# Key and value units and forget gates of a hybrid attention layer: plain fp32 products in place of split ones

## The chip, the cores and the metric

The kernel runs on all 8 cores of one Trainium2 chip. Each core has a matrix engine (PE, with its weight loads shown as PEld), a vector engine (DVE), a scalar engine (ACT), GpSimd (POOL) and a queue engine (SP) that issues DMAs, and an on-chip memory that DMAs fill from the main memory. The time of a run is that of its slowest core, in device microseconds (us); lower is better.

## The reference

One decoder layer for 256 tokens of width 2048, all in fp32. With `h = rms_norm(x)`:

```python
proj = h @ w_in      # q_a k_a v_a z_a f_a q_b k_b v_b z_b g_a g_b
log_f = log_sigmoid(f_a + b_forget)                       # 8 heads
y_a = forgetting_attention(q_a, k_a, v_a, log_f) * silu(z_a) @ w_o_fox
y_b = sliding_window_sink_attention(rope(q_b), rope(k_b), v_b, sinks) * silu(z_b) @ w_o_swa
out = (sigmoid(g_a) * y_a + sigmoid(g_b) * y_b) @ w_out
x = x + rms_norm(out)
x = x + sigmoid(x @ w_ple_gate) * (p @ w_ple)
```

The forgetting attention has 8 heads of 128, the windowed one 16 query heads of 64 on 2 key and value heads. Queries, gates and outputs are needed for a core's own tokens alone; keys, values and forget gates are needed for all 256.

## The kernel before

**Work of a core.** Four groups of two cores: a group owns 64 tokens (`OWN`), and the two cores of it differ in the order of the features and in which half of the output columns they make. A core reads nearly all weights, 123 units of 128 x 2048 fp32 (1 MB each), in one fixed order (`UNITS`), through a ring `w_st` of ten slots (`RING`). SP issues unit u when unit u - 10 is done (`unit_done`, lines 379 to 386). Each unit has its own landing semaphore count.

**Light units** (105 of them: queries, gates, output projections) hold the 64 own tokens stationary and stream weights 512 columns wide. `paired` (line 861) runs two such blocks beside each other in the two halves of the array, in plain fp32. In the profile an fp32 matmul has two records; those of reduced fp32 (`F32R`, rounded operands) have one.

**Heavy units** (18: `kb`, `vb`, eight `ka`, and eight for the four `va`) need all 256 tokens. They stand at fixed places among the light ones (`HEAVY`): units 1, 5, 9, 13, 18, 19, 25, 30, 37, 38, 44, 50, 56, 57, 63, 69, 76, 77. `ka`, `kb`, `vb` hold 128 weight columns stationary and stream the 256 tokens `hT`; `va` holds 128 tokens stationary and streams 256 weight columns. Both make 16 products of 128 x 128 by 256 columns per unit. Each product is made of three reduced matmuls, high by high, high by low and low by high:

```python
pe.matmul(out_, lhs[0], rhs[0], start=start, stop=False)
pe.matmul(out_, lhs[0], rhs[1], start=False, stop=False)
return pe.matmul(out_, lhs[1], rhs[0], start=False, stop=stop)
```

**Splits.** For these, ACT copies each quarter of a heavy unit into a rounded `w_hi` (line 470, two buffers), and DVE writes the remainder, `w_st - w_hi`, over the weights' slot as `w_lo` (line 617). Both start two units ahead (`LEAD`). PE waits for each quarter (`piece_ready`). The tokens times their gain are split likewise at the start, in 16 steps on ACT (line 591) and DVE (line 831) for the 192 others, and in one each for the own ones (lines 596, 840). The forget gates (`f_gates`, line 1053, once, behind unit 6) use 16 columns, high and low halves of their 8 weight columns, against high and low tokens: 32 reduced matmuls; `f_turn` adds the halves with a small folding matrix `f_fold` while it turns them.

**Order.** `AFTER` lists the tasks (evacuations, turns, scores, softmax steps) that every engine does behind each unit; each engine runs its list in order. DVE's masks (lines 622 to 627) are behind unit 3 on its list and ahead of the split of unit 5, `ka` 0. At the end, light units alone follow from unit 78 on.

Of the kernel before, what the change touches and what calls it, by code (L numbers as in the profile page):

```python
# [8 lines left out]
F32R = mybir.dt.float32r  # L9
# [8 lines left out]
P = 128  # L18
# [18 lines left out]
N = 512  # L37
# [19 lines left out]
SPLIT = ("kb", "vb", "ka", "va")  # L57
SK = UNIT // N
# [32 lines left out]
PARTS = 2  # L91
LEAD = 2
SPLITS = [_u for _u in range(U_END) if UNITS[_u][0] in SPLIT]

# [4 lines left out]
def _place(u, task, n):  # L99
    AFTER.setdefault(u, []).append((task, n))  # L100
# [32 lines left out]
_place(2, "small_split", 0)  # L133
# [53 lines left out]
def build(nc, w_stream, w_f, x_own, x_rest, p_own, small, out):  # L187
# [8 lines left out]
    with ctx:  # L196

        with ExitStack() as loaded:
            w_st = sb("w_st", [P, RING, UNIT], stack=loaded)
        w_lo = sb("w_lo", [P, RING, UNIT], F32R)  # L200
        w_hi = sb("w_hi", [P, PARTS, UNIT], F32R)

# [5 lines left out]
        h_own = sb("h_own", [P, KT, OWN])  # L208
# [15 lines left out]

        hT = sb("hT", [P, KT, 2, SEQ], F32R)
        h_high, h_low = hT[:, :, 0, :], hT[:, :, 1, :]
# [8 lines left out]

        w_f_pair = sb("w_f_pair", [P, KT, 2 * FOX_HEADS], F32R)
        f_fold = sb("f_fold", [2 * FOX_HEADS, FOX_HEADS])
# [10 lines left out]
        f_raw = qaT[0:2 * FOX_HEADS, 0:SEQ // OWN, :].rearrange("p h s -> p (h s)")  # L248
# [40 lines left out]
        hi_ready, lo_ready, unit_done = sem("hi_ready"), sem("lo_ready"), sem("unit_done")  # L289
# [12 lines left out]
        own_ready, own_high = sem("own_ready"), sem("own_high")  # L302
        rest_high, rest_ready = sem("rest_high"), sem("rest_ready")
        small_high, small_ready = sem("small_high"), sem("small_ready")
# [158 lines left out]
        def _(act):  # L463
            def w_high(h):
                u = SPLITS[h]
                if h >= PARTS:
                    act.wait_ge(unit_done, SPLITS[h - PARTS] + 1)
                unit_loaded(act, u, 1)
                for i in range(SK):
                    act.activation(w_hi[:, h % PARTS, piece(i)], w_st[:, u % RING, piece(i)], ACT.Copy).then_inc(hi_ready, 1)  # L470

            def evacuate(what, n):
# [15 lines left out]
                elif what == "ka":  # L488
                    act.wait_ge(rest_ready, KT)
# [53 lines left out]
            def task(what, n):  # L543
# [12 lines left out]
                elif what == "small_split":  # L556
                    act.wait_ge(f_loaded, 32)
                    act.activation(w_f_pair[:, :, 0:FOX_HEADS], w_f_sb[:, :, :], ACT.Copy).then_inc(small_high, 1)
# [3 lines left out]
                elif what == "turn_v":  # L562
                    act.wait_ge(t_done, T_INDEX[what, n] + 1)
                    act.wait_ge(rest_ready, KT)
# [5 lines left out]
                elif what == "f_gates":  # L570
                    act.wait_ge(t_done, T_INDEX[what, n] + 1)
                    act.wait_ge(trig_ready, 1)
                    act.activation(f_raw, t_bank((what, n))[0:2 * FOX_HEADS, 0:SEQ], ACT.Copy).then_inc(t_left((what, n)), 1)
# [15 lines left out]
            def rest_split(half):  # L589
                for k in range(half * KT // 2, (half + 1) * KT // 2):  # L590
                    act.activation(h_high[:, k, OWN:SEQ], xr[:, k, :], ACT.Copy, scale=gain_sb[:, 0, k:k + 1]).then_inc(rest_high, 1)

            act.wait_ge(x_loaded, 16)
            act.activation(own_sq, x_sb, ACT.Square).then_inc(square_ready, 1)
            act.wait_ge(own_ready, 1)
            act.activation(h_high[:, :, 0:OWN], h_own[:, :, :], ACT.Copy).then_inc(own_high, 1)
# [4 lines left out]
            for h in range(len(SPLITS)):  # L601
                if SPLITS[h] < LEAD:
                    w_high(h)
            for u in range(U_END):
                if u + LEAD in SPLITS:
                    w_high(SPLITS.index(u + LEAD))
                for what, n in AFTER.get(u, ()):
                    task(what, n)
# [3 lines left out]
        def _(dve):  # L612
            def w_low(h):
                u = SPLITS[h]
                for i in range(SK):
                    dve.wait_ge(hi_ready, SK * h + i + 1)
                    dve.tensor_tensor(w_lo[:, u % RING, piece(i)], w_st[:, u % RING, piece(i)],  # L617
                                      w_hi[:, h % PARTS, piece(i)].bitcast(F32), ALU.subtract).then_inc(lo_ready, 1)

# [10 lines left out]
            def constants():  # L630
                dve.wait_ge(ident_step, 2)
                dve.tensor_tensor(f_fold[:, :], ident[0:2 * FOX_HEADS, 0:FOX_HEADS], ident[0:2 * FOX_HEADS, FOX_HEADS:2 * FOX_HEADS],
                                  ALU.add).then_inc(const_ready, 1)

# [53 lines left out]
            def row_max(p):  # L688
                dve.wait_ge(scores_done, p + 1)
                dve.wait_ge(masks_ready, 1)  # L690
                if p >= 2:
                    dve.wait_ge(t_done, T_INDEX["probs_t", p - 2] + 1)
                else:
                    dve.wait_ge(rest_ready, KT)
# [27 lines left out]
            def task(what, n):  # L722
# [23 lines left out]
                elif what == "small_split":  # L746
                    dve.wait_ge(small_high, 1)
                    dve.tensor_tensor(w_f_pair[:, :, FOX_HEADS:2 * FOX_HEADS], w_f_sb[:, :, :], w_f_pair[:, :, 0:FOX_HEADS].bitcast(F32),
                                      ALU.subtract).then_inc(small_ready, 1)
# [78 lines left out]
            def rest_split(half):  # L828
                for k in range(half * KT // 2, (half + 1) * KT // 2):
                    dve.wait_ge(rest_high, k + 1)  # L830
                    dve.scalar_tensor_tensor(out=h_low[:, k, OWN:SEQ], in0=xr[:, k, :], scalar=gain_sb[:, 0, k:k + 1],
                                             in1=h_high[:, k, OWN:SEQ].bitcast(F32), op0=ALU.mult,
                                             op1=ALU.subtract).then_inc(rest_ready, 1)

            dve.wait_ge(x_loaded, 16)
            dve.tensor_tensor(h_own[:, :, :], x_sb[:, :, :], gain_sb[:, 0, :].unsqueeze(2).broadcast_to([P, KT, OWN]),
                              ALU.mult).then_inc(own_ready, 1)
            constants()
            dve.wait_ge(own_high, 1)
            dve.tensor_tensor(h_low[:, :, 0:OWN], h_own[:, :, :], h_high[:, :, 0:OWN].bitcast(F32), ALU.subtract).then_inc(own_ready, 1)  # L840
            for half in range(2):
                rest_split(half)
# [3 lines left out]
            for h in range(len(SPLITS)):  # L846
                if SPLITS[h] < LEAD:
                    w_low(h)
            for u in range(U_END):
                for what, n in AFTER.get(u, ()):  # L850
                    task(what, n)
                if u + LEAD in SPLITS:
                    w_low(SPLITS.index(u + LEAD))
# [3 lines left out]
        def _(pe):  # L857
# [6 lines left out]

            def three(out_, lhs, rhs, start, stop):

                pe.matmul(out_, lhs[0], rhs[0], start=start, stop=False)  # L867
                pe.matmul(out_, lhs[0], rhs[1], start=False, stop=False)  # L868
                return pe.matmul(out_, lhs[1], rhs[0], start=False, stop=stop)  # L869

            def parts(h, cols):
                return w_hi[:, h % PARTS, cols], w_lo[:, SPLITS[h] % RING, cols]

            def piece_ready(h, column):
                if column % N == 0:
                    pe.wait_ge(lo_ready, SK * h + column // N + 1)
# [6 lines left out]
            def unit(u):  # L883
# [328 lines left out]
```

## Time and profile before

| | |
|---|---|
| median of 3 runs | 412.39 us (411.5 to 413.64) |
| time of the profiled execution | 413.54 us |
| its span, slowest core (core 3) | 411.5 us |
| spans of the cores | 406.2 to 411.5 us |
| PE / DVE / ACT / POOL busy on core 3 | 346.3 / 100.6 / 94.5 / 30.6 us |
| moved by DMA | 132.08 MB, mean 321 GB/s |

The profile is that of one execution. The span goes from a core's first to its last instruction; the execution's own time also has what lies around it. A busy time is a union of records; PE's overlap, and their ends are modelled. Landing of a DMA is counted from its issue, so it includes the time that it queues behind earlier ones. A wait names the engine and line that released it.

### The profile page before, as it was taken

Reading aid. Unit: us, or ns where it says so; the run is one execution under the profiler, and the core shown is the slowest. Engines: PE = TensorE matmul, PEld = TensorE weight load, DVE = VectorE, ACT = ScalarE, POOL = GpSimd, SP = SyncE. Lnnn points to the kernel's source line nnn. Section 1 sums busy time; section 2 is a strip of 40 time slices with the busy share of each in tenths; the row PEclk is TensorE's granted clock in tenths of the full one; section 3 lists DMA queues with packets and bytes.
Section 4 is the critical chain, followed back from the end, with each engine's and each line's share of the span. In section 5 each row is a group of like instructions: output and inputs, shape, how many; then the busy total and the mean of one; then the engine's idle time right before and its main releaser. Section 6 shows DMA issues by size and latency. Waiting matters only on the chain.

```text
span 411.5 us, 5268 instructions; the slowest of 8 cores (406.2 to 411.5 us)
## 1 busy us (share of the span) xinstructions
PE 346.3 (84%) x2172; PEld 198.8 (48%) x2172; DVE 100.6 (24%) x229; ACT 94.5 (23%) x198; POOL 30.6 (7%) x36
## 2 busy tenths in 40 slices
PE   0296999999999999999999999699667666675886
PEld 0164775495646494737594663493212222131455
DVE  3658044531442511330602020310000110000401
ACT  4723134513331603131503021410100000000101
POOL 2896000000000000000000000000000000000000
PEclk9998999999999999999999999999998999999899
DMA  7999999999999999999999999999999999999971
GB/s 192 321 319 335 342 323 328 334 341 326 346 338 327 329 333 340 333 339 339 331 337 342 327 341 332 335 333 335 340 342 334 337 327 339 334 340 322 335 248 45
DMA packets 19462, 132.08 MB, mean 321 GB/s; under 512 B 2160, under 2 KB 2800, under 8 KB 3952
## 3 DMA queue, kind: packets, MB, share of 16 engines
q1 hardware_dynamic: 19440, 131.76, 95.8%
q8 instruction: 17, 0.28, 0.3%
q14 instruction: 5, 0.04, 0.0%
HBM read 131.49 MB, written 0.26 MB: 320 GB/s over the span
## 4 chain that ended last, share of the span: by engine, by line
PE 57%; DMA 37%; DVE 3%; SPq 1%; ACT 1%; issue 0%; DVEq 0%; ACTq 0%
DMA w_st<-w_stream 37%; PE acc L861 25%; PE acc L867 8%; PE acc L869 8%; PE acc L868 8%; PE sc L975 1%; PE yv L1012 1%; PE tp L953 1%; PE tp L1088 1%; PE tp L1053 1%; DVE window L625 1%; PE sc L985 1%; DVE neg_tri L627 1%; PE yv L1002 1%; DVE w_lo L617 1%; PE sc L988 0%
## 5 line engine op out<-in xcount | busy, mean ns | idle before, releaser
L861 PE MATMUL acc<-w_st,h_own 128*64 128x512 f32 x512 | 120.1, 605 | 1.5 <-DMA w_st<-w_stream 1.5
L861 PEld LDWEIGHTS acc<-w_st,h_own 128*64 128x64 f32 x512 | 33.9, 138 | 60.9 <-issue 59.1
L617 DVE TENSOR_TENSOR w_lo<-w_st,w_hi 128x512 fp32r<-128x512 f32 x72 | 46.4, 706 | 42.3 <-ACT w_hi L470 42.3
L867 PE MATMUL acc<-hT,w_hi 128*128 128x256 f32 x160 | 46.6, 291 | 4.9 <-DVE w_lo L617 4.9
L470 ACT ACTIVATE w_hi<-w_st 128x512 fp32r<-128x512 f32 x72 | 39.4, 619 | 35.3 <-DMA w_st<-w_stream 35.2
L861 PE MATMUL acc<-w_st,gates 128*64 128x512 f32 x128 | 31.0, 601 | 18.3 <-DMA w_st<-w_stream 18.3
L869 PE MATMUL acc<-hT,w_lo 128*128 128x256 f32 x160 | 45.5, 284 | 0.0
L868 PE MATMUL acc<-hT,w_hi 128*128 128x256 f32 x160 | 45.4, 284 | 0.0
L861 PE MATMUL acc<-w_st,yT 128*64 128x512 f32 x128 | 32.5, 630 | 13.0 <-DMA w_st<-w_stream 12.9
L867 PE MATMUL acc<-w_hi,hT 128*128 128x256 f32 x128 | 36.5, 285 | 2.5 <-DVE w_lo L617 2.5
L868 PE MATMUL acc<-w_lo,hT 128*128 128x256 f32 x128 | 36.0, 281 | 0.0
L869 PE MATMUL acc<-w_hi,hT 128*128 128x256 f32 x128 | 35.9, 281 | 0.0
L867 PEld LDWEIGHTS acc<-hT,w_hi 128*128 128x128 f32 x160 | 30.9, 193 | 9.3 <-issue 9.3
L868 PEld LDWEIGHTS acc<-hT,w_hi 128*128 128x128 f32 x160 | 30.8, 193 | 0.2 <-issue 0.2
L869 PEld LDWEIGHTS acc<-hT,w_lo 128*128 128x128 f32 x160 | 30.8, 193 | 0.0
L861 PEld LDWEIGHTS acc<-w_st,gates 128*64 128x64 f32 x128 | 9.2, 136 | 38.1 <-issue 35.6
L867 PEld LDWEIGHTS acc<-w_hi,hT 128*128 128x128 f32 x128 | 24.1, 188 | 6.1 <-issue 6.1
L861 PEld LDWEIGHTS acc<-w_st,yT 128*64 128x64 f32 x128 | 9.7, 141 | 32.7 <-issue 26.8
L485 ACT ACTIVATE chunk<-acc 128x512 f32<-128x512 f32 (+1 forms) x8 | 4.5, 568 | 87.8 <-PE acc L861 87.8
L869 PEld LDWEIGHTS acc<-w_hi,hT 128*128 128x128 f32 x128 | 24.1, 188 | 0.0
L868 PEld LDWEIGHTS acc<-w_lo,hT 128*128 128x128 f32 x128 | 24.1, 188 | 0.0
L861 PE MATMUL acc<-w_st,x_new 128*64 128x128 f32 (+1 forms) x192 | 15.3, 312 | 2.1 <-DMA w_st<-w_stream 1.5
(146 smaller groups left out, 239.2 us busy)
## 6 DMA issues: line engine op xcount, KB each, us to landing
w_st<-w_stream SPq DMA_DIRECT2D x121, 1024.0 KB, 23.0
xr<-x_rest SPq DMA_DIRECT2D x2, 768.0 KB, 9.2
w_st<-w_stream SPq DMA_DIRECT2D x3, 512.0 KB, 13.5
own_sb<-x_own SPq DMA_DIRECT2D x1, 538.5 KB, 6.2
w_st<-w_stream SPq DMA_DIRECT2D x2, 256.0 KB, 24.8
small_sb<-small SPq DMA_DIRECT2D x1, 256.0 KB, 11.5
out_y<-gated SPq DMA_DIRECT2D x1, 128.0 KB, 3.9
out_y<-gated SPq DMA_DIRECT2D x2, 64.0 KB, 1.6
```

Source lines behind the costliest of these rows:

```text
L470: act.activation(w_hi[:, h % PARTS, piece(i)], w_st[:, u % RING, piece(i)], ACT.Copy).then_inc(hi_ready, 1)
L485: act.activation(chunk[:, f % TURN_RING, c], bank(what, n)[:, c], ACT.Copy, scale=scale).then_inc(evacuated, 1)
L617: dve.tensor_tensor(w_lo[:, u % RING, piece(i)], w_st[:, u % RING, piece(i)], w_hi[:, h % PARTS, piece(i)].bitcast(F32), ALU.subtract).the ...
L625: dve.tensor_tensor(window[:, :], window[:, :], causal[:, :], ALU.add).then_inc(masks_ready, 1)
L627: dve.tensor_scalar(neg_tri[:, t, :], key_sb[:, :], col[:, 2 + t:3 + t], -1.0, ALU.is_ge, ALU.mult).then_inc(masks_ready, 1)
L861: r_ = pe.matmul(out_[b * OWN:(b + 1) * OWN, :], lhs, w_st[:, u % RING, at_ + b * n:at_ + (b + 1) * n], start=first, stop=last)
L867: pe.matmul(out_, lhs[0], rhs[0], start=start, stop=False)
L868: pe.matmul(out_, lhs[0], rhs[1], start=False, stop=False)
L869: return pe.matmul(out_, lhs[1], rhs[0], start=False, stop=stop)
L953: r_ = pe.transpose(out_[:, at_:at_ + P], src[:, at_:at_ + P], ident[:, :])
L975: r_ = pe.matmul(sc[a * OWN:(a + 1) * OWN, 0:SEQ], qbT[rows, p, :], kbT[rows, p // (SWA_PAIRS // SWA_KV), :], start=True, stop=True)
L985: pe.matmul(sc[:, 0:SEQ], log_f_rows[:, t, :, :].rearrange("p a s -> p (a s)"), neg_tri[:, t, :], start=(t == 0), stop=False)
```

## The change

Heavy units and forget gates are multiplied in plain fp32, straight from `w_st`, `hT` and `w_f_sb`. The splits of weights and tokens and their buffers and semaphores are gone; tokens are scaled into one fp32 `hT` by three DVE instructions, and `h_own` becomes a part of it. PE waits for a landed unit itself. Evacuations of `ka` and of `v`, and the first row maxima, wait for all squares of the tokens too (`rest_square`), as these read the memory that is used anew.

```diff
-        w_lo = sb("w_lo", [P, RING, UNIT], F32R)
-        w_hi = sb("w_hi", [P, PARTS, UNIT], F32R)
-        hT = sb("hT", [P, KT, 2, SEQ], F32R)
-        h_high, h_low = hT[:, :, 0, :], hT[:, :, 1, :]
+        hT = sb("hT", [P, KT, SEQ])
+        h_own = hT[:, :, 0:OWN]
...
                 elif what == "ka":
-                    act.wait_ge(rest_ready, KT)
+                    act.wait_ge(rest_ready, 2)
+                    act.wait_ge(rest_square, 1)
                     act.wait_ge(masks_ready, 1 + NT)
...
-                elif what == "small_split":
-                    act.wait_ge(f_loaded, 32)
-                    act.activation(w_f_pair[:, :, 0:FOX_HEADS], w_f_sb[:, :, :], ACT.Copy).then_inc(small_high, 1)
...
             for half in range(2):
-                rest_split(half)
+                dve.wait_ge(rest_loaded[half], 16)
+                k = slice(half * KT // 2, (half + 1) * KT // 2)
+                dve.tensor_tensor(hT[:, k, OWN:SEQ], xr[:, k, :], gain_sb[:, 0, k].unsqueeze(2).broadcast_to([P, KT // 2, REST]),
+                                  ALU.mult).then_inc(rest_ready, 1)
...
                 elif what in ("ka", "kb", "vb"):
-                    h = SPLITS.index(u)
-                    pe.wait_ge(rest_ready, KT)
-                    pe.wait_ge(own_ready, 2)
+                    pe.wait_ge(own_ready, 1)
+                    pe.wait_ge(rest_ready, 2)
                     for k in range(KT):
-                        piece_ready(h, k * P)
-                        r_ = three(bank(what, n)[:, 0:SEQ], parts(h, slice(k * P, (k + 1) * P)),
-                                   (h_high[:, k, :], h_low[:, k, :]), k == 0, k == KT - 1)
+                        if k % (KT // 2) == 0:
+                            unit_loaded(pe, u, k // (KT // 2))
+                        r_ = pe.matmul(bank(what, n)[:, 0:SEQ], w_st[:, u % RING, k * P:(k + 1) * P], hT[:, k, :],
+                                       start=(k == 0), stop=(k == KT - 1))
                 elif what == "va":
-                    h = SPLITS.index(u)
+                    unit_loaded(pe, u, 1)
                     for i in range(VK):
                         k = VK * j + i
-                        piece_ready(h, i * VN)
                         for t in range(NT):
-                            r_ = three(bank(what, n)[:, t * VN:(t + 1) * VN], [h_[:, k, t * P:(t + 1) * P] for h_ in (h_high, h_low)],
-                                       parts(h, slice(i * VN, (i + 1) * VN)), k == 0 and t == 0, k == KT - 1 and t == NT - 1)
+                            r_ = pe.matmul(bank(what, n)[:, t * VN:(t + 1) * VN], hT[:, k, t * P:(t + 1) * P],
+                                           w_st[:, u % RING, i * VN:(i + 1) * VN], start=(k == 0 and t == 0),
+                                           stop=(k == KT - 1 and t == NT - 1))
...
                 elif what == "f_gates":
-                    pe.wait_ge(small_ready, 1)
+                    pe.wait_ge(f_loaded, 32)
                     for k in range(KT):
-                        for part in (h_high, h_low):
-                            r_ = pe.matmul(t_bank((what, n))[0:2 * FOX_HEADS, 0:SEQ], w_f_pair[:, k, :], part[:, k, :],
-                                           start=(k == 0 and part is h_high), stop=(k == KT - 1 and part is h_low))
+                        r_ = pe.matmul(t_bank((what, n))[0:FOX_HEADS, 0:SEQ], w_f_sb[:, k, :], hT[:, k, :],
+                                       start=(k == 0), stop=(k == KT - 1))
```

## Rows read from the trace of the kernel before

**Rows 1.** The page's 40 equal slices: busy tenths, DMA share in tenths, its rate:

```profile
PE   0296999999999999999999999699667666675886
...
DMA  7999999999999999999999999999999999999971
GB/s 192 321 319 335 342 323 328 334 341 326 346 338 327 329 333 340 333 339 339 331 337 342 327 341 332 335 333 335 340 342 334 337 327 339 334 340 322 335 248 45
```

**Rows 2.** Windows: length, busy time (instructions) of each engine, clock, DMA share, rate:

```profile
45.00:245.00 200.00, 199.39 (x1305) 124.72 (x1302) 58.85 (x149) 58.85 (x131) 2.31 (x5) 1.00 1.00 335
...
280.00:382.00 102.00, 70.76 (x315) 23.94 (x316) 4.57 (x7) 4.27 (x7) 0.00 (x0) 0.98 1.00 336
```

**Rows 3.** PE's waits: engine, line, its releaser: us in total, times, longest:

```profile
PE acc L861 <- DMA w_st<-w_stream: 34.3, 33, 2.0
...
PE acc L867 <- DVE w_lo L617: 7.4, 4, 4.0
```

**Rows 4.** Timeline of PE, first and last units: start, length, instruction:

```profile
18.25 3.28 PE L861 MATMUL acc<-w_st,h_own 128*64 128x512 f32 x8
...
401.48 1.97 PE L861 MATMUL acc<-w_st,x_new 128*64 128x128 f32 x32
403.96 3.71 PE L861 MATMUL acc<-w_st,x_new 128*64 128x128 f32 x64 [0.51 <-DMA w_st<-w_stream]
```

**Rows 5.** DMA issues in 174:176 and 212:217 us (us to landing); the second's start:

```profile
w_st<-w_stream SPq DMA_DIRECT2D x1, 1024.0 KB, 17.2
...
w_st<-w_stream SPq DMA_DIRECT2D x1, 1024.0 KB, 17.7
...
215.05 0.33 SPq L386 DMA_DIRECT2D w_st<-w_stream  x1
```

**Rows 6.** DMA issues of core 7 in 176:177 and 216:217 us:

```profile
w_st<-w_stream SPq DMA_DIRECT2D x1, 1024.0 KB, 14.4
...
w_st<-w_stream SPq DMA_DIRECT2D x1, 1024.0 KB, 15.7
```

**Rows 7.** Part 6 of the page, the smallest store: KB each, us to landing:

```profile
out_y<-gated SPq DMA_DIRECT2D x2, 64.0 KB, 1.6
```

**Rows 8.** Timeline of PE inside a heavy unit: start, length, instruction:

```profile
73.63 0.28 PE L867 MATMUL acc<-hT,w_hi 128*128 128x256 f32 x1
...
73.98 0.59 PE L1072 MATMUL tp<-values_mem 128*128 128x256 f32 x2
```

**Rows 9.** The chain, 73 to 78 us: start, length, what:

```profile
74.14 0.43 PE tp L1072 x2
74.57 1.87 PE acc L861 x8
76.44 1.06 PE tp L1077 x4
```

**Rows 10.** The chain in order of time, 36 to 66 us:

```profile
46.75 3.65 PE tp L1053 x32
```

**Rows 11.** Groups of instructions by line: busy us, mean ns, idle before:

```profile
L617 DVE TENSOR_TENSOR w_lo<-w_st,w_hi 128x512 fp32r<-128x512 f32 x72 | 46.4, 706 | 42.3 <-ACT w_hi L470 42.3
...
L470 ACT ACTIVATE w_hi<-w_st 128x512 fp32r<-128x512 f32 x72 | 39.4, 619 | 35.3 <-DMA w_st<-w_stream 35.2
```

**Rows 12.** Timeline of core 3, all engines:

```profile
6.94 1.23 DVE L836 TENSOR_TENSOR h_own<-own_sb 128x1024 f32<-128x1024 f32 x1 [6.94 <-DMA own_sb<-x_own]
...
37.05 0.36 PE L867 MATMUL acc<-hT,w_hi 128*128 128x256 f32 x1 [3.97 <-DVE w_lo L617]
```

**Rows 13.** Window of PE over ka 0:

```profile
37.05:44.50 7.45, 7.45 (x50) 0.77 1.00 327
```

**Rows 14.** Timeline of PE on core 7, behind ka 0:

```profile
46.01 1.94 PE L861 MATMUL acc<-w_st,h_own 128*64 128x512 f32 x8
```

**Rows 15.** Span and mean granted clock of cores:

```profile
core 3: 411.5 us, clock 0.986
...
core 7: 410.6 us, clock 0.988
```

More of the change, by code:

```diff
@@ L90 @@
 RING = 10
-PARTS = 2
-LEAD = 2
-SPLITS = [_u for _u in range(U_END) if UNITS[_u][0] in SPLIT]
 AFTER = {}
@@ L196, in build @@
     with ctx:
-        with ExitStack() as loaded:
-            w_st = sb("w_st", [P, RING, UNIT], stack=loaded)
-        w_lo = sb("w_lo", [P, RING, UNIT], F32R)
-        w_hi = sb("w_hi", [P, PARTS, UNIT], F32R)
+        w_st = sb("w_st", [P, RING, UNIT])
         own_sb = sb("own_sb", [P, OWN_LOADED])
@@ L288, in build @@
         last_loaded = [sem(f"last_loaded{i}") for i in range(len(LAST_PIECES) - 1)]
[L289 removed]
+        unit_done = sem("unit_done")
         evacuated = sem("evacuated")
@@ L463, in _ @@
         def _(act):
[L464 to L470, printed above, removed]
             def evacuate(what, n):
@@ L563, in task @@
                     act.wait_ge(t_done, T_INDEX[what, n] + 1)
-                    act.wait_ge(rest_ready, KT)
+                    act.wait_ge(rest_ready, 2)
+                    act.wait_ge(rest_square, 1)
                     act.wait_ge(pow_ready, 2)
@@ L572, in task @@
                     act.wait_ge(trig_ready, 1)
-                    act.activation(f_raw, t_bank((what, n))[0:2 * FOX_HEADS, 0:SEQ], ACT.Copy).then_inc(t_left((what, n)), 1)
+                    act.activation(f_raw, t_bank((what, n))[0:FOX_HEADS, 0:SEQ], ACT.Copy).then_inc(t_left((what, n)), 1)
                 elif what == "f_exp":
@@ L612, in _ @@
         def _(dve):
[L613 to L618, printed above, removed]
             def masks():
@@ L693, in row_max @@
                 else:
-                    dve.wait_ge(rest_ready, KT)
+                    dve.wait_ge(rest_ready, 2)
+                    dve.wait_ge(rest_square, 1)
                 dve.tensor_tensor_reduce(probs[:, p % 2, :], sc[:, 0:SEQ], (window if p < SWA_PAIRS else causal)[:, :],
@@ L745, in task @@
                     dve.tensor_tensor(kaT[:, n, :], kaT[:, n, :], r_keys, ALU.mult).then_inc(ka_scaled, 1)
[L746 to L749, printed above, removed]
                 elif what == "rotate_q":
@@ L826, in task @@
                     dve.tensor_tensor(v, v, tgb[:, tiles_of("ya", n), :], ALU.add).then_inc(m_ready, 1)
[L828 to L833, printed above, removed]
             dve.wait_ge(x_loaded, 16)
-            dve.tensor_tensor(h_own[:, :, :], x_sb[:, :, :], gain_sb[:, 0, :].unsqueeze(2).broadcast_to([P, KT, OWN]),
+            dve.tensor_tensor(h_own, x_sb[:, :, :], gain_sb[:, 0, :].unsqueeze(2).broadcast_to([P, KT, OWN]),
                               ALU.mult).then_inc(own_ready, 1)
             constants()
-            dve.wait_ge(own_high, 1)
-            dve.tensor_tensor(h_low[:, :, 0:OWN], h_own[:, :, :], h_high[:, :, 0:OWN].bitcast(F32), ALU.subtract).then_inc(own_ready, 1)
             for half in range(2):
-                rest_split(half)
+                dve.wait_ge(rest_loaded[half], 16)
+                k = slice(half * KT // 2, (half + 1) * KT // 2)
+                dve.tensor_tensor(hT[:, k, OWN:SEQ], xr[:, k, :], gain_sb[:, 0, k].unsqueeze(2).broadcast_to([P, KT // 2, REST]),
+                                  ALU.mult).then_inc(rest_ready, 1)
             dve.wait_ge(t_done, T_INDEX["own_sums", 0] + 1)
@@ L845, in _ @@
             mean_square(slice(0, P), slice(0, 1), t_bank(("own_sums", 0))[:, 0:1]).then_inc(t_left(("own_sums", 0)), 1)
-            for h in range(len(SPLITS)):
-                if SPLITS[h] < LEAD:
-                    w_low(h)
             for u in range(U_END):
@@ L863, in paired @@
                 return r_
[L865 to L876, printed above, removed]
             def take_bank(what, n):
@@ L1061, in task @@
                         r_ = pe.matmul(t_bank((what, n))[:, t * FOX_HEADS:(t + 1) * FOX_HEADS], f_raw[:, t * P:(t + 1) * P],
-                                       f_fold[:, :], start=True, stop=True)
+                                       ident[0:FOX_HEADS, 0:FOX_HEADS], start=True, stop=True)
                     r_.then_inc(t_done, 1)
```

30 lines of the change are left out of this document (3 added, 27 removed).

## The prediction

> **What bounds the kernel now.** I read, in this order, the page's slices, windows, PE's waits, the timeline, and the time of DMA issues to landing. DMA stands at 9 tenths in nearly every slice, and PE at 9 only up to slice 27 [rows 1]. The windows say the same in two stretches: from 45 to 245 us PE is busy for 199.39 of 200 us while DMA moves 335 GB/s, and from 280 to 382 us PE is busy for only 70.76 of 102 us while DMA moves 336 GB/s [rows 2]. So the stream of weights runs at one pace whatever PE does, and it sets the time. PE's own waits confirm it: 34.3 us behind landings of weights and 7.4 us behind the split on DVE, nearly nothing else [rows 3]. The pace comes from the first and last units' matmuls: (403.96 - 18.25) / 122 = 3.16 us per 1 MB unit [rows 4].
>
> What protects the stream is the ring of ten slots. A unit is issued when the unit ten before it is done (line 384), so SP always waits for PE; that is harmless as long as the queue holds other transfers. The margin is the time from issue to landing: 17.2 us for the unit issued at 175 us (behind ka 4) and 17.7 for the one at 215.05 (behind va 2) [rows 5]; on core 7 it is 14.4 and 15.7 at its like places [rows 6]. Any microsecond by which PE gets later comes off this margin and off nothing else, until the queue runs dry. A unit alone in the queue needs its own transfer, 3.16, and the latency: a 64 KB store takes 1.6 us [rows 7]. So the margin is spent at 4.8 us.
>
> **The change part by part.**
>
> *Matmuls of the heavy units.* 18 units (kb, vb, 8 ka, 8 half va) hold 16 products each of 128 weights columns by 256. Now each is three reduced matmuls; three of ka 1 and the plain one behind them start within 73.98 - 73.63 = 0.35 us, 0.117 each [rows 8]. That is 5.6 us a unit. The trace has plain fp32 matmuls of the very shape: L1072, one instruction, two records, takes 0.43 us in the chain just behind reduced ones, and L1077, two instructions in four records, takes 1.06, so 0.53 each with the change-over [rows 9]. Bounds: 0.43 and 0.53. I take 0.432, since 16 follow each other and the pair of 512-column blocks on L861 also runs at twice this (1.87 for two pairs with its start) [rows 9]. So 16 x 0.432 = 6.9 us against 5.6: 1.29 us more per unit, 23 us in all.
>
> The rows show that one plain product takes longer than three reduced ones, 0.43 against 0.35 us [rows 8, 9]. The Trainium skill, "FP8 and Floating Point Precision", section "TensorE Precision Notes", says that true fp32 takes four passes through the array (high by high, high by low, and so on); the split makes only three of these. By that rule at the price of a reduced pass the product would be 4 x 0.117 = 0.47 us; the trace's 0.43 agrees in kind and is a little cheaper.
>
> *Forget gates.* 32 reduced matmuls take 3.65 us [rows 10]; 16 plain ones at 0.432 take 6.9: 3.3 us more. The turn of the gates keeps its matmuls.
>
> *Splits taken away.* DVE loses 46.4 us (L617) and ACT 39.4 (L470) [rows 11], and their 16 steps each for the tokens. All this is hidden but for PE's 7.4 us in four waits [rows 3]. The large one is at ka 0: PE has waited for DVE, which is still at its masks, for 3.97 us when the first matmul starts at 37.05 [rows 12]. Behind that stop part of the unit runs at the lower of the clock's two levels (1.2 instead of 2.4 GHz): the granted clock averages 0.77 over it and it takes 7.45 us [rows 13]. After the change it starts when its weights are there and PE is free. Unit 0 ends at 18.25 + 3.28 = 21.53 [rows 4]; kb takes 6.9 and 0.2 for its start, to 28.6, and three light units of 1.8 follow, so ka 0 starts at 34.0 (PE stops at 33.1 now) and ends at 41.1 instead of 44.5: 3.4 us won. On core 7 the unit ends at 46.0 [rows 14]: 4.9 won. The other three waits, 3.4 us in all, lie at the start or behind 240 us, where PE soon waits for weights anyway: no gain. In place of 16 split steps the tokens get two DVE multiplications of 1536 columns; at 1.23 us for 1024 columns [rows 12] that is 1.85 each, over before 15 us, while the first weights are used at 18.25 [rows 4]: nothing. ACT's new wait for all squares (ahead of the evacuations of ka and v) is for work that it does itself at 15 us; behind it stand ACT's later evacuations, and PE would be who waits, but it is met long before: nothing. DMA issues, their order, their queue and their bytes don't change.
>
> *The sum.* How late is PE when each unit is issued? At the end of the second half of va 2 (215.05) twelve heavy units have followed ka 0: 12 x 1.29 + 3.3 - 3.4 = 15.4 us. Margin 17.7 - 15.4 = 2.3, against 4.8 needed: the stream stops for 2.5 us. At 175 us the stream still holds: nine units, 11.5 late, 5.7 left. Core 7: at 176 us 10.0 late of 14.4, 4.4 left, 0.4 stop; at its 216 us 13.9 late of 15.7 + 0.4, 2.2 left, 2.6 stop; 3.0 in all. Core 3 goes from 411.5 to 414.0 and core 7 from 410.6 to 413.6 [rows 15]. Landings jitter, and 16 queues don't run dry together, so I add 0.5: 3 us. Behind 245 us only va 3 is heavy; at the light units PE works 1.9 of each 3.16 us and catches up; the end behind the last landing stays. The profiled execution took 413.54 us by its own time, so 416.5; the median of the runs lies 1.15 below that: 412.39 + 3 = 415.4. The bounds of the needed margin are the transfer alone, 3.16 (0.9 us lost: 413.3), and two transfers with the latency, 7.9 (5.6 lost: 418.0); the forecast's own range is 413.3 to 418.
>
> **Rivals.**
>
> *The stall is absorbed or made up: no measurable change.* A core's stream isn't at its own limit: the last unit, for whose landing PE waits, starts 403.96 - 401.48 = 2.48 us behind the one before it, when other cores run out of work [rows 4]. If cores run dry at different moments, the others speed up then, and a core that lost 2.5 us wins it back in 2.5 / (3.16 - 2.48) = 3.7 units. Against it: all cores have the same order, and the spans of cores 3 and 7 differ by 0.9 us only [rows 15]. The time would be 412.4 to 414. The Trainium skill, "HBM Reference", section "Specifications (TRN2)", states this sharing: the two cores of a pair divide one domain's bandwidth, and a core that streams alone gets more than its share; the trace's 2.48 us agrees.
>
> *The plain product costs more.* At 0.47 us: 1.87 per unit and 3.8 for the gates; with ka 0's gain down to 2.2, 12 x 1.87 + 3.8 - 2.2 = 24.0 late at 215 us, 24.0 + 4.8 - 17.7 = 11.1 lost: 423.5. At 0.53: 2.86, 4.8 and 0.2; 34.3 + 4.8 - 0.2 = 38.9 late, 26.0 lost: 438. For it speaks L1077; against it that the change-over is paid once and not 16 times [rows 9].
>
> *Faster: the stream gains pace.* Without the splits some 86 us of DVE and ACT work [rows 11] no longer touch the memory into which the stream writes. If that lifted the mean from 335 to the best slice's 346 GB/s [rows 1], the 386 us of stream would shrink by 12.3 us, the stall would grow from 2.5 to about 9, and the time would be 409. Against it: with 59 us of work on each of DVE and ACT in 200 us the stream made 335, with 4.6 and 4.3 in 102 us 336 [rows 2]. The mean decides from about 344 GB/s on: 10.3 us less stream against 8.3 of stall.
>
> **How the numbers follow.** A change of 0.5%, 2.1 us, is about what a measurement of this kernel can tell. Chances: the stall as forecast 0.58, made up 0.26, dearer product 0.10, faster pace 0.06. Of the forecast's 0.58 some 0.06 lies at its low end, under 414.5, and counts as no change with the made-up case: 0.32. Slower is the rest of it and the dearer product: 0.62. Faster is 0.06. The range of 411.6 to 420 leaves out the faster pace and most of the dearer product, 0.15 in all.
>
> **What would show it.** Right: matmuls of hT and w_st on two records 0.216 us apart; heavy units of 6.9 us; PE without a wait between 34 and 240 us; margins of 5 to 7 us at 175 us, under 5 near 215 us, with a dip of the DMA rate there; PE's waits for weights resuming later than now. Wrong: margins that stay above 8 us (early gains or the product's price mis-sized), a rate above 340 GB/s, or PE waiting on ACT or DVE where the splits had stood.

## The result, and the profile after

The changed kernel took 420.13 us (median of 4 runs, 418.72 to 420.51), the kernel before beside it 413.01 (4 runs, 411.5 to 414.52): a ratio of 1.017, interval 1.0135 to 1.0205. Medians and ratios, here and below, leave out executions in which one half of the chip ran slower than the other. That is slower, clear of the noise and as forecast, but by 7.1 us and not by 3. On the 412.39 us shown ahead, the ratio gives 419.4; the median itself lies 0.13 us above the range's upper end of 420. The profiled execution took 418.72 us, its slowest core 416.9. It is the shortest of the four, 5.2 us above the profiled one of before (413.54), so the traces below account for less than the 7.1.

The page of the kernel after, to be read against [rows 1]: its 40 slices of 10.4 us, one group, and the weights' issues to landing.

```profile
PE   0499999999999999999999999999998666665895
...
DMA  7999999999999997998999899999999999999992
...
GB/s 199 319 322 335 331 338 332 344 337 329 325 333 324 326 320 268 283 317 256 314 341 335 291 320 328 338 334 336 344 333 347 331 329 336 336 345 335 337 319 102
...
L864 PE MATMUL acc<-hT,w_st 128*128 128x256 f32 x320 | 72.9, 387 | 2.4 <-DMA w_st<-w_stream 2.4
...
w_st<-w_stream SPq DMA_DIRECT2D x121, 1024.0 KB, 15.3
```

The rate falls in slices 15, 16, 18 and 22 (counted from 0: 156 to 240 us), to 256 to 291 GB/s, where [rows 1] had 327 to 340 in the same four. On both sides it stands as before. The last row is the margin: a unit lands 15.3 us behind its issue (median), where the page of before has 23.0.

Windows of core 4 after (length, busy time of PE, PEld, DVE, ACT, POOL, clock, DMA share, GB/s). The first and last answer to [rows 2].

```profile
45.00:245.00 200.00, 200.00 (x990) 118.25 (x989) 24.14 (x90) 28.76 (x74) 1.59 (x4) 1.00 0.97 318
150.00:240.00 90.00, 90.00 (x446) 55.61 (x446) 7.29 (x27) 9.42 (x25) 1.19 (x3) 1.00 0.93 303
280.00:382.00 102.00, 80.58 (x378) 33.70 (x379) 5.26 (x8) 5.38 (x10) 0.00 (x0) 1.00 1.00 337
```

The same stretch of core 3 before:

```profile
150.00:240.00 90.00, 90.00 (x569) 55.28 (x568) 19.02 (x45) 21.83 (x49) 1.19 (x3) 1.00 1.00 336
```

So 90 us of stream moved at 303 in place of 336 GB/s, 8.8 us of stream lost on this core. In the two profiled executions the span of the slowest core grew by 5.4 us, from 411.5 [rows 15] to 416.9, and the mean over eight cores by 6.2, from 408.9 to 415.1.

The same stretch cut into 40 slices of 2 us shows where. DMA rate in 160:240 us, core 3 before:

```profile
GB/s 336 360 336 336 328 303 340 373 352 340 336 324 340 319 336 324 369 348 320 324 328 336 328 356 332 348 340 320 360 344 340 336 315 336 328 360 307 324 328 348
```

Core 4 after:

```profile
DMA  9833999999999558998999999999999999957999
GB/s 336 307 127 86 418 254 315 246 303 299 311 348 356 217 70 369 385 283 209 299 270 332 328 348 311 369 340 328 332 365 336 352 320 315 340 221 209 377 324 307
```

There are three holes: at 164 to 168, 186 to 190 and 230 to 234 us. Each lies where the queue's next unit is issued late, behind a heavy one: behind the second half of `va` 1 (unit 38 done, unit 48 issued at 165.5), behind `ka` 4 (unit 54, 186.7) and behind the second half of `va` 2 (unit 67, 230.5). DMA issues of core 4 in 165:166, 186:187 and 230:231 us, us to landing at the end, to be read against [rows 5]:

```profile
w_st<-w_stream SPq DMA_DIRECT2D x1, 1024.0 KB, 6.0
...
w_st<-w_stream SPq DMA_DIRECT2D x1, 1024.0 KB, 8.0
...
w_st<-w_stream SPq DMA_DIRECT2D x1, 1024.0 KB, 7.1
```

The first hole on core 4 from near: DMA share in 162:170 us, in 40 slices of 0.2 us, each packet counted from its start:

```profile
DMA  9995498667363131130110000964339979989999
```

All 16 DMA engines move unit 47 until 163.5 us. Then they finish their parts of it one by one (worked out from the packets: 13 are at work at 163.75 us, 4 at 165.0, none at 166.75) and have nothing else to do, since unit 48 is issued only at 165.5. Its first packets start at 167.1, and from 167.8 on nearly all 16 work again. Over the eight cores, the 16 engines stood idle for 6.8 us on average between 45 us and the landing of unit 113, in the kernel before for 1.8; unit 113 lands 5.3 us later. So what the stream lost is time in which engines that were through with their own part had nothing queued.

PE's own work on core 4, from the timeline (start, length, instruction):

```profile
34.30 7.14 PE L864 MATMUL acc<-hT,w_st 128*128 128x256 f32 x32 [0.19 <-DMA w_st<-w_stream]
41.38 1.94 PE L801 MATMUL acc<-w_st,hT 128*64 128x512 f32 x8
...
43.62 7.07 PE L979 MATMUL tp<-hT,values_mem 128*8 128x256 f32 x32
```

and from the chain in order of time (start, length, what):

```profile
216.45 14.01 PE acc L872 x64
230.46 0.22 PE tp L1013 x2
...
241.19 6.91 PE acc L864 x32
```

PE's waits (us in total, times, longest), for [rows 3]:

```profile
PE acc L801 <- DMA w_st<-w_stream: 25.1, 22, 2.2
...
PE acc L864 <- DMA w_st<-w_stream: 2.4, 2, 2.2
```

The 7.4 us behind DVE's split are gone, and 34.3 us behind landings are 27.5.

Mean landing of a unit over the eight cores, worked out from the landings in the two traces, in us:

| unit | 20 | 47 | 55 | 72 | 90 | 113 | last |
|---|---|---|---|---|---|---|---|
| before | 81.2 | 167.9 | 193.3 | 247.8 | 304.6 | 377.4 | 403.8 |
| after | 80.6 | 166.0 | 196.4 | 253.2 | 309.8 | 382.7 | 410.1 |

Up to unit 47 the stream of the kernel after is 1.9 us ahead; from 47 to 72 it needs 3.49 us per unit instead of 3.20; from 72 to 113 both need 3.16. The last 1.0 us is lost behind unit 118: the last four units land 2.5 to 2.9 us apart before and 2.8 to 3.1 after.

### The profile page after: what moved, and what is told of

Read it like the earlier page. It is cut to its first block, busy times and chain, and to the rows that moved or that the text cites. A ratio compares the mean times of both kernels' runs of the same rounds, so it can differ in the third digit from the quotient of the medians.

```text
span 416.9 us, 4509 instructions; the slowest of 8 cores (412.6 to 416.9 us)
## 1 busy us (share of the span) xinstructions
PE 371.3 (89%) x1884; PEld 204.5 (49%) x1884; DVE 46.7 (11%) x140; ACT 49.4 (12%) x108; POOL 23.9 (6%) x36
## 4 chain that ended last, share of the span: by engine, by line
PE 70%; DMA 27%; SPq 2%; issue 0%; DVE 0%; ACT 0%; DVEq 0%
PE acc L801 32%; DMA w_st<-w_stream 27%; PE acc L864 15%; PE acc L872 13%; PE tp L979 2%; PE tp L880 1%; PE sc L902 1%; PE sc L912 1%; PE yv L939 1%; PE tp L1013 1%; SPq L371 1%; PE yv L929 1%; PE sc L915 1%; SPq L363 0%; PE tp L1002 0%
## 5 line engine op out<-in xcount | busy, mean ns | idle before, releaser
L801 PE MATMUL acc<-w_st,hT 128*64 128x512 f32 x512 | 119.8, 606 | 1.3 <-DMA w_st<-w_stream 1.3
L864 PE MATMUL acc<-hT,w_st 128*128 128x256 f32 x320 | 72.9, 387 | 2.4 <-DMA w_st<-w_stream 2.4
L864 PEld LDWEIGHTS acc<-hT,w_st 128*128 128x128 f32 x320 | 61.2, 194 | 15.4 <-issue 7.1
L801 PEld LDWEIGHTS acc<-w_st,hT 128*64 128x64 f32 x512 | 33.6, 137 | 62.2 <-issue 59.8
L872 PE MATMUL acc<-w_st,hT 128*128 128x256 f32 x256 | 56.8, 381 | 0.0
L872 PEld LDWEIGHTS acc<-w_st,hT 128*128 128x128 f32 x256 | 48.1, 190 | 9.9 <-issue 3.6
L801 PEld LDWEIGHTS acc<-w_st,x_new 128*64 128x64 f32 x192 | 11.6, 137 | 5.4 <-issue 2.5
L880 PEld LDWEIGHTS tp<-ident,chunk 128*128 128x128 f32 x64 | 7.1, 145 | 13.3 <-issue 13.2
L880 PE MATMUL tp<-ident,chunk 128*128 128x128 f32 x64 | 11.3, 296 | 1.0 <-ACT chunk L462 0.8
L462 ACT ACTIVATE chunk<-acc,r_col 128x512 f32<-128x512 f32 x8 | 5.5, 687 | 34.2 <-PE acc L801 34.2
## 6 DMA issues: line engine op xcount, KB each, us to landing
w_st<-w_stream SPq DMA_DIRECT2D x121, 1024.0 KB, 15.3
small_sb<-small SPq DMA_DIRECT2D x1, 256.0 KB, 10.9
```

The lines of the kernel that those rows point to most:

```text
L462: act.activation(chunk[:, f % TURN_RING, c], bank(what, n)[:, c], ACT.Copy, scale=scale).then_inc(evacuated, 1)
L801: r_ = pe.matmul(out_[b * OWN:(b + 1) * OWN, :], lhs, w_st[:, u % RING, at_ + b * n:at_ + (b + 1) * n], start=first, stop=last)
L864: r_ = pe.matmul(bank(what, n)[:, 0:SEQ], w_st[:, u % RING, k * P:(k + 1) * P], hT[:, k, :], start=(k == 0), stop=(k == KT - 1))
L872: r_ = pe.matmul(bank(what, n)[:, t * VN:(t + 1) * VN], hT[:, k, t * P:(t + 1) * P], w_st[:, u % RING, i * VN:(i + 1) * VN], start=(k == 0 ...
L880: r_ = pe.transpose(out_[:, at_:at_ + P], src[:, at_:at_ + P], ident[:, :])
```

## The experiments

They ran on three other chips, where the kernel before took 405.8 to 406.7 us; on the one of them where it was profiled its units landed 3.13 us apart (3.16 to 3.21 on the first chip). Times are medians, ratios with 95% intervals are against the kernel before on the same chip. "Issue to landing" is the least that each core shows in the middle of the stream, from one profiled execution of each kernel.

**Plain products with 14 slots.** The change with its own ring made longer, so that a unit is issued four units earlier:

```diff
-RING = 10
+RING = 14
```

> The changed kernel with a ring of 14 slots instead of 10 (four more fit into the memory that the splits gave back). Margin theory (PE gets some 15 us late by unit 57, the ring of ten is used up, the stream of weights stops three times): each slot adds 3.16 us of margin, 12.6 in all, so the smallest time from issue to landing rises from about 5 to over 15 us, no stop is left, and the time falls by the 5 to 7 us that the change cost, to 411 to 413.5. Rival 1 (plain products or their wider reads slow the stream itself): no gain, 418 to 420, with a low rate of the stream between 150 and 240 us as now. Rival 2 (PE's added 27 us reach the end in another way): 416 or more.

404.7 us, ratio 0.9952 (0.9924 to 0.998). PE is as late as in the kernel after (unit 57 done at 229.3 us, there 229.5), and units 47 to 72 land 3.11 us apart. Issue to landing is 6.2 to 10.9 us at its least, at unit 71, where over 15 was expected: at this one place the margin is nearly used up again. The loss is gone with PE's work unchanged, so it is the ring's margin and nothing that the plain products do to the stream. DMA rate in 160:240 us, core 7: none of the three holes is left, but there is a small new one at 228 to 232 us, where the margin of this core is least:

```profile
GB/s 336 344 336 348 344 332 352 299 332 324 356 340 336 320 336 352 344 352 356 332 328 324 320 352 360 356 336 344 320 369 332 324 340 344 291 209 311 401 315 320
```

**Plain products with 12 slots**, the same edit with 12.

> The changed kernel with 12 slots. Margin theory: 6.3 us more margin, smallest time from issue to landing about 8.5 us; if a stop begins at 7 to 8 us, 0 to 0.5 us are lost, so 411 to 414; if only at 4.8 us as the prediction had it, nothing is lost. Rivals: 418 to 420.

409.7 us, ratio 1.0077 (1.0042 to 1.0113). Some 3 us were lost where 0 to 0.5 was expected. Issue to landing fell to 4.8 to 6.8 us, mostly at unit 69, and units 47 to 72 took 3.29 us each. The expectation went by the first chip's pace. A likely reason is that with units 3.13 us apart the stream runs further ahead, and the queue is shorter by that.

**The kernel before, PE made late.** Eleven further reduced matmuls ahead of each heavy unit (22 ahead of the first half of a `va`), and 28 ahead of the gates, written to a bank that the unit's own first product overwrites:

```diff
+EXTRA = 11
...
+                    piece_ready(h, 0)
+                    for _ in range(EXTRA):
+                        pe.matmul(bank(what, n)[:, 0:SEQ], h_high[:, 0, 0:P], h_high[:, 0, :], start=True, stop=True)
...
+                    for _ in range(28):
+                        pe.matmul(t_bank((what, n))[0:2 * FOX_HEADS, 0:SEQ], w_f_pair[:, 0, :], h_high[:, 0, :], start=True, stop=True)
```

> The kernel before, splits and all, with PE made as late as by the change: 11 reduced matmuls of 0.117 us more per heavy unit (22 ahead of the first half of a va) and 28 ahead of the forget gates, all into accumulators that are started anew behind them. Margin theory: PE's time alone decides; lateness as after the change plus the 3.4 us of ka 0's stall, which stays: 9 to 11 us slower than before, 422 to 424, with the same dips of the stream. Rival (the removal of the splits, or plain fp32 itself, costs the time): near 413, at most 2 us slower.

420.8 us, ratio 1.0345 (1.0317 to 1.0374): 14 us. Splits, weights and tokens are as before, and the slowdown is there, with stops at the same units 48, 54 and 67 and earlier ones at 28 and 29 (units 47 to 72 at 3.52 us, 20 to 47 at 3.32, issue to landing down to 4.7 to 6.3). It is larger than the change's own, since `ka` 0's stall stays and PE is later by it. That PE's lateness alone is enough is shown; its size was again expected too small (9 to 11 us).

**Plain products, fewer of them.** Left out is a part of the sums: in `ka`, `kb`, `vb` and `va` 3 of 16 products, in the gates every second feature tile.

```diff
+                        if k in (4, 9, 12):
+                            continue
...
-                    for k in range(KT):
+                    for k in range(0, KT, 2):
```

> The changed kernel with PE's work in heavy units cut to what it was before: 13 of the 16 products per heavy unit and 8 of the 16 of the forget gates (3 of 16 feature tiles of keys and values are left out of the sum, and half of those of the gates). Margin theory: 5.6 us per unit, ka 0's stall gone, so PE is earlier than before and no stop is left: 410.5 to 413. Rival (plain fp32 slows the stream, or the rows' pace of landing depends on the splits): 415 or more.

404.8 us, ratio 0.9948 (0.9926 to 0.997). Issue to landing never falls under 16 us, the pace is 3.12 to 3.13 throughout. With 13 plain products per unit (5.6 us, as long as the 48 reduced ones) the loss is gone: second evidence that no other property of the change slows the stream.

**The kernel before once more**, on the second of these chips.

> The kernel before, unchanged, to have its profile on the chip of the experiments, where it runs in 407 us. Both theories: the stream of weights lands at 3.12 to 3.15 us per unit (the kernels without splits landed at 3.11 to 3.12 there), PE's unit times as in the profile shown, and so a smaller time from issue to landing, 13 to 16 us at its smallest. If the splits slow the stream, the pace is 0.5% or more above that of the kernels without them.

406.3 us, ratio 0.9998 (0.9975 to 1.002). Its least issue to landing is 9.1 to 15.1 us and its units 47 to 72 land 3.13 us apart: 9 us of margin, on the core that had least, cost nothing that shows. 13 to 16 was expected.

**Half the lateness.** As above with `EXTRA = 5` and 14 ahead of the gates.

> The kernel before with about half of the extra PE time: 5 more reduced matmuls per heavy unit (10 ahead of a va) and 14 ahead of the gates, 7 to 8 us late by unit 57 and without the gain at ka 0. Margin theory: the loss is not in proportion, since the ring swallows the first part: 0 to 3.5 us (0 if a stop begins at 4.8 us, 2.5 if it begins near 7), of the 14 us that the full extra cost. Rival (PE's time reaches the end in proportion): half of 14 us, 7 us.

410.2 us, ratio 1.0082 (1.005 to 1.0115): 3.3 us, where a stop that begins near 7 us gave 2.5 and a loss in proportion to PE's work 7. Half of the lateness costs a quarter of the loss (3.3 of 14), so there is a margin that has to be used up first. Issue to landing falls to 5.4 to 7.1 us.

**The kernel before with 6 slots**, `RING = 6` and nothing else.

> The kernel before with 6 slots of weights instead of 10 and nothing else changed: margin smaller by 12.6 us with PE as fast as before. Margin theory: the stream stops at the same places as after the change (near units 48 to 54 and 29), and the loss tells where a stop begins: 3 to 4 us slower if at 4.8 us as the prediction had it, 6 to 7 us slower if near 7. Rival (the ring doesn't matter, plain products slow the stream): no change.

414.8 us, ratio 1.022 (1.018 to 1.0261). PE's work isn't touched, and the loss is 9 us, where a threshold of 4.8 gave 3 to 4 and one of 7 gave 6 to 7. Units 10 to 20 land 3.52 us apart, 20 to 47 3.24, at an issue to landing of 5.1 to 6.1 at its least. A margin threshold of 4.8 us is refuted without any change of the products.

**Fewer products, with the traffic of the splits.** The kernel with parts of the sums left out, and beside it 72 copies of 512 columns on ACT and 72 subtractions on DVE, whose results nothing uses (they read the tokens, and write buffers of their own):

```diff
+                for i in range(4):
+                    act.activation(w_hi[:, h % 2, piece(i)], hT[:, 2 * i:2 * i + 2, :].rearrange("p k s -> p (k s)"), ACT.Copy).then_inc(hi_ready, 1)
...
+                    dve.tensor_tensor(w_lo[:, piece(i)], hT[:, 2 * i:2 * i + 2, :].rearrange("p k s -> p (k s)"),
+                                      w_hi[:, h % 2, piece(i)].bitcast(F32), ALU.subtract).then_inc(lo_ready, 1)
```

> The kernel of e4 (plain, 3 of 16 products left out of the heavy units and 8 of 16 of the gates) with the work of the splits put back on ACT and DVE: 72 copies of 512 columns to a rounded buffer and 72 subtractions, read from the scaled tokens and not used by PE. It asks where the 0.5% gain of e1 and e4 over the kernel before comes from. If traffic of ACT and DVE slows the stream: pace of landing up by 0.3 to 0.7%, 406 to 408, like the kernel before. If it came from the stall at ka 0 or the start alone: 404 to 405.5 like e4.

405.1 us, ratio 0.9962 (0.9938 to 0.9986), the same as without the traffic. Window 45:245 us, columns as above, without it (core 4):

```profile
45.00:245.00 200.00, 200.00 (x988) 113.15 (x988) 24.60 (x90) 30.20 (x77) 1.59 (x4) 1.00 1.00 339
```

and with it (core 2):

```profile
45.00:245.00 200.00, 199.93 (x988) 112.72 (x984) 59.20 (x148) 59.74 (x133) 1.58 (x4) 1.00 1.00 340
```

DVE and ACT work twice as long, and the stream moves 340 GB/s against 339. So work of DVE and ACT of this size doesn't slow the stream. It reads the tokens and not a landed unit, but the kernel before, with its real splits, lands units 20 to 113 3.13 us apart on the same chip, this one 3.12.

**The kernel after once more**, on the third of these chips.

> The changed kernel, unchanged, on the chips of the experiments, where the kernel before takes 407 us and units land 3.12 us apart instead of 3.17 to 3.20. Margin theory: PE's times are the same on every chip, so a faster stream leaves PE later relative to it and the stops are longer: 9 to 11 us slower than before, a ratio of 1.022 to 1.027, more than the 1.017 of the result. Rival (a cost of the plain products in the stream, in proportion to the time): 1.017 again.

415.1 us, ratio 1.0228 (1.0185 to 1.0271). The same change costs more on a chip whose units land 3.13 us apart, where, as the expectation had it, the stream is further ahead of PE and the ring's margin is smaller; the two intervals just overlap. Units 47 to 72 take 3.51 us each, the least issue to landing is 4.7 to 6.3, on seven cores again at unit 48, 54 or 67. The engines are idle for 9.5 us up to unit 113, in the kernel before, on the second chip, for 1.6, and unit 113 lands 8.5 us later.

**Plain products, heavy units further apart.** Ten slots; from `ka` 1 on the heavy units stand at 14, 20, 21, 28, 34, 42, 43, 50, 57, 64, 65, 72, 78, 86 and 87:

```diff
-         25: ("ka", 2, 0), 30: ("ka", 3, 0), 37: ("va", 1, 0), 38: ("va", 1, 1), 44: ("ka", 4, 0), 50: ("ka", 5, 0),
+         28: ("ka", 2, 0), 34: ("ka", 3, 0), 42: ("va", 1, 0), 43: ("va", 1, 1), 50: ("ka", 4, 0), 57: ("ka", 5, 0),
```

> The changed kernel with its heavy units farther apart: from ka 1 on, about one light unit more stands between them, so that va 2 is at 64 and 65 instead of 56 and 57 and va 3 at 86 and 87 instead of 76 and 77. Ring of 10, same work, same bytes. Margin theory: each light unit takes PE 1.3 us less than it takes the stream, so by va 2 PE is 10 us less late and no stop or a short one is left: 405 to 408, ratio 0.995 to 1.003. Rival (PE's added time reaches the end whatever the order): 415 or more.

407.0 us, ratio 1.0025 (0.9998 to 1.0051): 2.0 of the 2.3% are back with the products as they are. DMA rate in 160:240 us, core 0: what is left are stops at units 53 and 54 (here at 176 to 180 and 182 to 184 us), where the margin falls to 4.8 to 6.7 us:

```profile
GB/s 328 352 377 336 352 344 283 377 41 197 328 0 356 348 307 262 279 287 315 319 381 332 336 336 340 360 348 356 344 332 336 348 360 369 315 344 340 340 369 332
```

**The kernel before with the same places.**

> The kernel before with the same wider places of heavy units. Margin theory: its smallest time from issue to landing was 9 to 15 us on this chip and a stop begins near 7 to 8, so little is to be won: 404.5 to 407, ratio 0.995 to 1.0. If it reaches the 0.995 of e1, e4 and e8, their gain came from margin too; if it stays at 1.0, it came from the start (the stall at ka 0), which this edit leaves.

406.2 us, ratio 0.9995 (0.9964 to 1.0026). Before had margin enough: more of it gains nothing. So the half per cent by which three kernels here beat the one before is hardly margin.

**A lone unit.** Plain products with two slots, so that most units are issued when nothing else is on its way.

> The changed kernel with 2 slots, so that a unit is issued with at most one other in the queue and mostly alone: it measures the disputed time of a lone unit from issue to landing. As the prediction took it (transfer 3.16 and latency 1.6): 4.8 us, less if the other cores' streams are idle at that moment. If the lone unit is what makes stops begin at 7 us or more: 6 to 7 us. The kernel itself takes 650 to 900 us.

634.4 us in the profiled execution (650 to 900 expected). Part 6 of its page:

```profile
w_st<-w_stream SPq DMA_DIRECT2D x121, 1024.0 KB, 5.9
```

Over all cores, the 221 units of 15 to 111 whose predecessor had landed before their issue took 4.6 us at least, 5.2 in the median and 7.4 at most; the first packet started after 1.0 us and the first of a unit's 16 parts landed after 4.4 us (medians). With 2 to 3 us of the unit before still to come it was 5.9, with 3 to 5 us 6.7. So 4.8 us was a fair price of a lone unit, and still the wrong threshold.

## Why the prediction was right in direction and wrong in size

**What bounds the kernel: right.** The stream sets the time. PE was late by 15 us and the kernel lost only what the stream lost; with 14 slots it lost nothing.

**Plain product 0.432 us, heavy unit 6.9 us: right.** 64 records of two units take 14.01 us and 32 of one 6.91, 0.216 to 0.219 each, so 0.43 to 0.44 a product, against 0.35 for the three reduced ones [rows 8]. The rival of a dearer product (0.47 or 0.53) falls. The Trainium skill, "FP8 and Floating Point Precision", section "TensorE Precision Notes", gives four passes to true fp32; priced at [rows 8]' 0.117 us each that is 0.47 a product, and the measured 0.432 is 8% less, so the rule holds for the order of the two forms and the measurement decides the price.

**Gates +3.3 us, `ka` 0's stall -3.4 us: right.** The gates take 7.07 us instead of 3.65 [rows 10]. `ka` 0 starts at 34.30 and ends at 41.38, 3.1 us ahead of [rows 13]'s 44.50.

**PE 15.4 us late behind `va` 2: right.** Unit 67 was issued at 215.05 us on core 3 before [rows 5] and at 230.5 on core 4 after. There is no PE wait in 45:245 us (200.00 us busy of 200).

**"So the margin is spent at 4.8 us": this step failed.** Transfer and latency of one unit were taken as the threshold over which the stream loses nothing. The prediction took the whole unit as one transfer that waits for its turn; the 16 engines take their parts separately, and the one that is through first idles while the last still works. With 4.8 the prediction found that "at 175 us the stream still holds", 5.7 us left, and it didn't work out the place ahead of it at all, the unit issued behind `va` 1, unit 48. It is issued at 155.1 us on core 3 before and lands 18.0 us later; with eight heavy units behind `ka` 0 the sum gives 8 x 1.29 + 3.3 - 3.4 = 10.2 us late, 7.8 left. The stream after was also 1.9 us ahead by then, and 5.9 is what is left; core 4 shows 6.0, and the first hole, with more than 4.8 us to go. At unit 54, behind `ka` 4, it is 8.0 us, the stream being late itself by then, and there is the second hole. The landings of the kernel after, all cores, units 15 to 111, sorted by how much of the unit before was still to come when a unit was issued:

| us until the unit before lands | 0 to 2 | 2 to 3 | 3 to 4 | 4 to 5 | 5 to 6 | 6 to 8 | 8 to 10 | over 10 |
|---|---|---|---|---|---|---|---|---|
| units | 13 | 15 | 9 | 8 | 46 | 141 | 146 | 398 |
| issue to landing | 5.65 | 7.21 | 7.74 | 8.01 | 8.84 | 10.24 | 12.20 | 20.17 |
| landing behind the unit before | 4.24 | 4.62 | 4.06 | 3.49 | 3.32 | 3.28 | 3.18 | 3.14 |

A unit that takes 7 to 8 us from issue to landing, with 2 to 4 us of the unit before still to come, already arrives 0.9 to 1.5 us late. The 45 units of the first four columns make up 5.9 us per core (their excess over 3.15 us, divided by eight): several holes, not one. By the queue's own account nothing should be lost at 7 us: a lone unit needs about 5. What lies between is how far the engines are apart. In the kernel after, the 16 parts of a unit land 3.2 us apart in the median (2.4 to 4.0 for the middle half); on core 4 the first part of unit 47 landed at 163.9 us, the last at 166.9, and unit 48 was issued at 165.5, when 12 of the 16 engines already had nothing to do. Its packets began 1.6 us after that. So to lose nothing a unit has to be issued before the first engine is through, not before the last one is, and 1 to 1.6 us earlier still: with one transfer of 3.1 us and 3 us between the engines that makes 7 to 8 us, an estimate from these rows. In the kernel before, with its longer queue, the parts land 6.9 us apart in the median.

**The size with the right threshold.** At unit 67 the sum's own terms with a needed margin of 7.1 us, its measured issue to landing, give 15.4 + 7.1 - 17.7 = 4.8 us lost. That is no test of the threshold, since the 7.1 is read from the same landing (237.6 us on core 4 against 232.8 on core 3 before); it says what the term cost. An estimate for the whole ring (a unit lands at the later of issue plus latency and the landing before, plus its transfer) with a latency of 4 instead of 1.6 us, a value chosen to fit, gives 5.7 us on the first chip and 10 on the fast ones for the change (measured 7.1 and 9.4), 3.6 with 12 slots (3.1), 0 with 14, 15.3 for the full extra matmuls (14), 2.4 for the half (3.3) and 6.4 for 6 slots (9). It orders them rightly but for 12 slots and the half, which lie 0.2 us apart, and it is 2.6 us short for 6 slots. On the first chip 1.4 us are missing against the medians and 0.6 against the landings, which are 5.3 us late at unit 113 and 6.3 at the last; why 1.0 us is lost behind unit 118 stays open. PE's lateness still grows to 17.4 us with `ka` 6 and 7, which the prediction passed over, but the units issued behind them cost nothing: the landings' mean lateness is 5.4 us at unit 72 and 5.3 at 113.

**The bounds.** The needed margin was bounded by 3.16 and 7.9 us, and 4.8 taken. The runs put it near the upper end, and the 5.6 us given for it as the loss were still 1.5 short.

**The pace.** The row at 403.96 us in [rows 4] has 64 matmuls, where one of these units has 32, so it is the start of unit 121 with 122 behind it: the pace is (403.96 - 18.25) / 121 = 3.19 us and not 3.16. The 2.48 us ahead of it are the distance of units 120 and 121. Neither changes the sum by more than 0.03 us.

**The signs.** Records 0.216 us apart, heavy units of 6.9 to 7.1 us and PE without a wait are there. The margin at unit 54 is 5.6 to 8.0 us, near the 5 to 7 forecast; at unit 67 it is 4.8 to 7.1 us and under 5 on one core only. Where one dip of the rate was forecast there are three.

**Rivals.** Made up later: no. From unit 72 to 113 the stream needs 129.6 us before and 129.5 after, a 5.3 us gap that stays. A little is made up at once: behind the first hole core 4 moves 418 GB/s for 2 us. Later there is nothing, as all cores stop at the same three units. The Trainium skill, "HBM Reference", section "Specifications (TRN2)", has the two cores of a pair share one bandwidth, and a core that streams alone get more; the 418 GB/s agree with that, but a lasting gain from a partner's stop is not to be seen here, as all cores issue unit 48 at 163.7 to 165.5 us of their own spans. Faster pace: the stream of the kernel after was 1.3% faster from unit 20 to 47 (3.17 against 3.21 us), but on the chips of the experiments there is no such difference (3.13 us with and without the splits, 339 and 340 GB/s without and with their traffic); on the first chip it stays open.

**A version that beats both**, by half a per cent, is the change with 14 slots: 0.9952 (0.9924 to 0.998) of the kernel before. Where its 2 us come from isn't settled. The controls speak against the traffic of the splits (0.9962 with it) and against margin (0.9995 for the kernel before with more). `ka` 0's earlier start is common to the three kernels that have the gain, but it was not tried alone.

## What to carry to other kernels

A prefetch ring's slack is its time from issue to landing: hold an engine's growing lateness against it at every place where a slot comes free late, not only at the latest, and ask for 8 to 10 us left with transfers of 3 us, not for one transfer and its latency: the slack must last until the first of the DMA engines is through, not the last. What a change frees in memory can be spent on slots, and long units can be spread; the one took back all and the other nearly all of a loss that looked like the matmuls' own price. The same slack seems worth less on a chip with a faster stream (1.017 here, 1.023 there).

## What the runs showed of the hardware that was not expected

A 1 MB unit alone takes 5.2 us (median of 221, 4.6 to 7.4) and one in a full queue 3.1 to 3.2 us, and between the two the price isn't the larger of them: with 2 to 4 us of the unit before still to come, units arrive 4.1 to 4.6 us behind it. Its 16 parts land 3.2 us apart (median) in the kernel after and 6.9 us apart in the kernel before, where more is queued; when the queue runs short, the engines that are ahead idle. Chips differ: the kernel before took 413.0 us with units 3.16 to 3.21 us apart on one, and 405.8 to 406.7 on three others, 3.13 us apart where it was profiled.
